# Finishing each residual row in its own tile's turn, and three smaller changes of order, in a two-block transformer kernel on one core

**Trace summary.** The page is one execution under the profiler, slowest core; times in us unless marked ns, Lnnn a source line. Parts: engine busy times, 40 slices in busy tenths (PEclk is TensorE's granted clock), DMA queues, the critical chain, the costliest instruction groups (busy, mean ns, idle before and its releaser), DMA issues.

```text
span 2034.0 us, 28787 instructions
## 1 busy us (share of the span) xinstructions
PE 1925.4 (95%) x11452; PEld 1554.2 (76%) x11452; DVE 1075.4 (53%) x1503; ACT 868.8 (43%) x1203; POOL 603.9 (30%) x254
## 2 busy tenths in 40 slices
PE   5998999999979999979999999999999999999997
PEld 3887777776867888867747888888788778888885
DVE  5123666766256566786985552354525555513543
ACT  4343565666236555453424442344332344423432
POOL 1321011011211111133324343444444334344433
PEclk8999999999989999999999999999999999999999
DMA  8211211221211112122212332232322222323231
GB/s 304 67 63 39 84 53 54 83 74 43 95 48 55 51 53 63 53 79 67 73 42 75 102 95 92 94 104 93 100 87 93 84 93 86 101 93 104 87 100 52
DMA packets 47219, 166.56 MB, mean 82 GB/s; under 512 B 5488, under 2 KB 5744, under 8 KB 47088
## 3 DMA queue, kind: packets, MB, share of 16 engines
q1 hardware_dynamic: 45360, 162.03, 24.3%
q10 hardware_dynamic: 1728, 2.71, 0.4%
HBM read 162.62 MB, written 2.10 MB: 81 GB/s over the span
## 4 chain that ended last, share of the span: by engine, by line
PE 59%; DVE 6%; ACT 2%; issue 1%; POOL 0%; ACTq 0%; DVEq 0%
PE ps L559 19%; PE ps L561 18%; PE ps L560 18%; DVE wS L1968 1%; PE ps L842 1%; ACT sq L1046 1%; DVE wS L1472 1%; DVE hf L1472 1%; DVE X L1478 1%; DVE Alo L1478 0%; DVE acc L1472 0%; PE ps L775 0%; PE ps L857 0%; PE ps L858 0%; PE ps L859 0%
## 5 line engine op out<-in xcount | busy, mean ns | idle before, releaser
L1456 POOL TENSOR_TENSOR wlo<-raw,whi 128x1024 fp32r<-128x1024 f32 x241 | 588.4, 2455 | 1281.1 <-ACT whi L1028 1281.1
L1028 ACT ACTIVATE whi<-raw 128x1024 fp32r<-128x1024 f32 x251 | 258.2, 1055 | 479.2 <-PE ps L561 469.2
L559 PE MATMUL ps<-Ahi,whi 128*128 128x512 f32 (+1 forms) x784 | 312.0, 398 | 21.3 <-DVE Alo L1478 10.1
L561 PE MATMUL ps<-Ahi,wlo 128*128 128x512 f32 (+1 forms) x784 | 307.5, 392 | 0.0
L560 PE MATMUL ps<-Alo,whi 128*128 128x512 f32 (+1 forms) x784 | 307.0, 392 | 0.0
L559 PEld LDWEIGHTS ps<-Ahi,whi 128*128 128x128 f32 x784 | 149.9, 191 | 58.8 <-issue 12.5
L1472 DVE TENSOR_TENSOR ps<-ps,rstd 128x1024 f32<-128x1024 f32 (+1 forms) x60 | 69.7, 1162 | 215.2 <-PE ps L561 179.7
L560 PEld LDWEIGHTS ps<-Alo,whi 128*128 128x128 f32 x784 | 150.2, 192 | 32.1 <-issue 0.5
L561 PEld LDWEIGHTS ps<-Ahi,wlo 128*128 128x128 f32 x784 | 150.1, 191 | 32.0
L1478 DVE SCALAR_TENSOR_TENSOR cv<-ps,vec,cv 128x511 f32<-128x511 f32 (+1 forms) x176 | 131.9, 749 | 70.4 <-ACT cv L1046 65.7
L559 PE MATMUL ps<-Fhi,whi 128*128 128x512 f32 x416 | 163.9, 394 | 3.5 <-DVE Flo L1472 3.5
(11 more groups left out here) (285 smaller groups left out, 3670.2 us busy)
## 6 DMA issues: line engine op xcount, KB each, us to landing
raw<-in_units SPq DMA_DIRECT2D x299, 512.0 KB, 3.5
X<-in_xT SPq DMA_DIRECT2D x4, 512.0 KB, 9.4
out_xT<-X SPq DMA_DIRECT2D x8, 256.0 KB, 2.1
CX<-in_ctxT SPq DMA_DIRECT2D x4, 256.0 KB, 9.8
acc<-in_rope ACTq DMA_DIRECT2D x1, 384.0 KB, 3.1
gmw<-in_gmw ACTq DMA_DIRECT2D x1, 384.0 KB, 3.1
bs<-in_bs ACTq DMA_DIRECT2D x1, 384.0 KB, 3.7
vec<-in_vec ACTq DMA_DIRECT2D x1, 312.5 KB, 4.6
```

Of the source, the lines that this page charges most:

```text
L559: nc.tensor.matmul(out, sh, mh, start=first, stop=False)
L561: return nc.tensor.matmul(out, sl, mh, start=False, stop=last)
L1028: nc.scalar.activation(whi[:, s % CONV, :], raw[:, c % RAW, :], ACT.Copy).then_inc(sem("whi"), 1)
L1456: nc.gpsimd.tensor_tensor(wlo[:, s % CONV, :], raw[:, plan.unit_at[("split", s)] % RAW, :], whi[:, s % CONV, :].bitcast(fp32), ALU.subtrac ...
```

**Old kernel.**

- runs: 2042.78, 2034.82, 2039.76 us; median 2039.76
- profiled execution: 2036.04 us; its span 2034.0 us
- mean granted clock of TensorE: 0.978
- busy: TensorE, its weight load: 95%, 76%
- busy: VectorE, ScalarE, GpSimd: 53%, 43%, 30%

**Computes.**

```python
# first block: layer 0 is latent attention (16 heads), layer 1 gated linear attention (4 heads)
for i in range(2):
    hx = rms_norm(x, norm_g[i]) * (1 + scx) + sx          # ctx likewise
    yc, yx = mla_mixer(hc, hx, ...) if i == 0 else gla_mixer(hc, hx, ...)
    x = x + gx * yx                                       # and ctx = ctx + gc * yc once
x = rms_norm(x, final_g)
# second block
p = rmsnorm(h) @ ev_w_in                                  # state space scan on 256 channels,
h = h + concat(s5_mixer(p[:, :256]), gmlp_mixer(p[:, 256:])) @ ev_w_out
h = h + conv_ffn(rmsnorm(h))                              # ffn0, hidden width 2816
h = h + shortconv_mixer(rmsnorm(h) @ od_w_in) @ od_w_out
h = h + conv_ffn(rmsnorm(h))                              # ffn1
out = rmsnorm(h, final_norm_g)
```

**Modification.** Rows are finished in their own turn: after tile m is waited for (ScalarE) or added (VectorE), the squares, high half, low half and sum of row m follow, where row m-1's stood. Where a PSUM tile holds two rows, both are added first and then both finished. This holds for n1, f1, f2 and the three calls of `feed` (ev to ffn0, dn to mix1, od to ffn1). In mv, `convert` stands ahead of the four evictions of the V tile. The PSUM buffers are: su0 from 3 to 1, ss of f1 from 0 to 2, col from 1 to 0, su1 from 2 to 3; with that su0 waits for row 4 of l1 and no longer for row 7, and sx0 for su1 and no longer for su0. In the last head, the states stand ahead of all tables but one, and the table of 64 between the sums of o3 and normed(3).

```diff
--- before.py
+++ after.py
@@ -266,10 +266,10 @@
         for m in range(4, 8):
             tile(("l1", m), [("resid", RAT["l1"] + m + 1)], ktiles("wout1", m), slots=[(1, 2, 0, 3)[m - 4]])
         for m in range(2):
-            tile(("su", m), [("su", m + 1)], ktiles("ein", m))
+            tile(("su", m), [("su", m + 1)], ktiles("ein", m), slots=[(1, 3)[m]])
             if m == 0:
-                norm("f1")
-                tile("col", [("f_col", 1)])
+                tile(("ss", "f1"), [("n_rs", 2 * NI["f1"] + 1)], slots=[2])
+                tile("col", [("f_col", 1)], slots=[0])
         for w in range(3):
             for j in SX_AT[w]:
                 tile(("sx", j), [("sx", j + 1)])
@@ -1179,9 +1179,7 @@
             pair_high(PAIRS - 1)
             for m in range(8):
                 psum(("l0", m))
-                if m:
-                    squares("n1", both, lambda k: [("resid", k + 1), ("residc", k + 1)], [m - 1])
-            squares("n1", both, lambda k: [("resid", k + 1), ("residc", k + 1)], [7])
+                squares("n1", both, lambda k: [("resid", k + 1), ("residc", k + 1)], [m])
             ac.dma_start(wg[:, :], a["wg"]).then_inc(sem("glc"), 16)
             ac.dma_start(masks[:, :, :], a["masks"]).then_inc(sem("glc"), 16)
             root("n1")
@@ -1309,9 +1307,8 @@
 
             for m in range(8):
                 psum(("l1", m) if m > 3 else ("l1b", m // 2))
-                if m:
-                    gains_and_squares(m - 1)
-            gains_and_squares(7)
+                for k in range(m - 1, m + 1) if m in (1, 3) else [m] * (m > 3):
+                    gains_and_squares(k)
             for t, n in [(gmw, "gmw"), (bs, "bs")]:
                 ac.dma_start(t[tuple([slice(None)] * len(t.shape))], a[n]).then_inc(sem("evc"), 16)
             nc.scalar.preload_act_table_set(LOG_EXP)
@@ -1331,10 +1328,10 @@
                 for j in SX_AT[w]:
                     psum(("sx", j))
                 ps = psum(("mv", w))
+                convert(plan.index[("mv", w)])
                 for t in range(TX):
                     act(mV[:, t, w * 256:(w + 1) * 256], ps[:, t * 256:(t + 1) * 256], ACT.Gelu_apprx_tanh, None,
                         col_rstd[:, 2 * t:2 * t + 1], "mv")
-                convert(plan.index[("mv", w)])
 
             nc.scalar.preload_act_table_set(LOG_EXP)
             for t in range(TX):
@@ -1381,9 +1378,8 @@
 
                 for m in range(8):
                     psum(("evb", m // 2) if end[0] == "ev" and m < 4 else (*end, m))
-                    if m:
-                        ahead(m - 1)
-                ahead(7)
+                    for k in range(m - 1, m + 1) if m == 1 else [m] * (m > 1):
+                        ahead(k)
 
             def ffn(l):
                 for f in range(2):
@@ -1429,8 +1425,7 @@
             for m in range(8):
                 psum(("dn", 1, 1, m))
                 if m:
-                    squares("f2", only, lambda k: [("resid", RAT["f11"] + k + 1)], [m - 1])
-            squares("f2", only, lambda k: [("resid", RAT["f11"] + k + 1)], [7])
+                    squares("f2", only, lambda k: [("resid", RAT["f11"] + k + 1)], [0, 1] if m == 1 else [m])
             root("f2")
 
 
@@ -1665,9 +1660,8 @@
                 resid(("l0", m), m, mod[:, 0, 32 + 2 * m:33 + 2 * m])
                 ps = psum(("l0", m))
                 stt(CX[:, m, :], ps[:, T:N], mod[:, 0, 33 + 2 * m:34 + 2 * m], CX[:, m, :], MUL, ADD, "residc")
-                if m > 1:
-                    sums("n1", [m - 1])
-            sums("n1", [7])
+                if m:
+                    sums("n1", [m])
             ve.wait_ge(sem("n_rs"), 2 * NI["n1"] + 2)
             for k in range(KD):
                 modulated(1, k, Ahi, Alo)
@@ -1865,20 +1859,18 @@
                 diagonal()
                 if final_head:
                     s5_factors()
-                    for b in LEVELS[:3]:
-                        table(b)
                 else:
                     logs(h + 1)
                     start(h + 1)
                 states(h)
                 if final_head:
-                    for b in LEVELS[3:6]:
+                    for b in LEVELS[:6]:
                         table(b)
                 else:
                     ctx_keys(h + 1)
             sums("o3")
+            table(LEVELS[6])
             normed(3)
-            table(LEVELS[6])
 
             def ahead_f1(k):
 
@@ -1892,11 +1884,12 @@
             ve.wait_ge(sem("s5c"), 16 * 3)
             for m in range(0, 2):
                 resid(("l1b", m // 2), m, mod[:, 1, 32 + 2 * m:33 + 2 * m], at=m % 2 * T)
-                if m:
-                    ahead_f1(m - 1)
+            for k in range(2):
+                ahead_f1(k)
             for m in range(2, 4):
                 resid(("l1b", m // 2), m, mod[:, 1, 32 + 2 * m:33 + 2 * m], at=m % 2 * T)
-                ahead_f1(m - 1)
+            for k in range(2, 4):
+                ahead_f1(k)
 
             zr, zi = (sp[:, i, :].rearrange("p (g o) -> p g o", o=1).to_broadcast([P, SG, 32]) for i in (15, 16))
             t0, t1, t2 = (tmp[:, 0, i * 256:(i + 1) * 256].rearrange("p (g o) -> p g o", o=32) for i in range(3))
@@ -1909,12 +1902,11 @@
             stt(lC[:, 1, :, :], t1, -1.0, t2, MUL, SUB, "lZ")
             for m in range(4, 6):
                 resid(("l1", m), m, mod[:, 1, 32 + 2 * m:33 + 2 * m])
-                ahead_f1(m - 1)
+                ahead_f1(m)
 
             for m in range(6, 8):
                 resid(("l1", m), m, mod[:, 1, 32 + 2 * m:33 + 2 * m])
-                ahead_f1(m - 1)
-            ahead_f1(7)
+                ahead_f1(m)
             nsq[0] += 8
             stt(facc[:, T:2 * T], facc[:, 0:T], eps1[:, 0:1], facc[:, T:2 * T], MUL, ADD, "f_sum")
             do(nc.vector.tensor_copy(step.rearrange("p (g t) -> p g t", g=SG), sp[:, 3, :].rearrange("p (g o) -> p g o", o=1).to_broadcast([P, SG, P])))
@@ -2111,9 +2102,8 @@
             ffn(1)
             for m in range(8):
                 resid(("dn", 1, 1, max(m, 1)), m, at=T if m == 1 else 0)
-                if m > 1:
-                    sums("f2", [m - 1])
-            sums("f2", [7])
+                if m:
+                    sums("f2", [m])
             ve.wait_ge(sem("n_rs"), 2 * NI["f2"] + 2)
             for k in range(KD):
                 stt(X[:, k, :], X[:, k, :], v_("final_g2", k), rstd[:, 0:T], MUL, MUL, "out")
```

**Outcome.** The kernel now needs 0.52% less time.

The changed kernel takes 2026.16 us (median of 6 runs, 2020.57 to 2030.24) against 2037.33 for the kernel before (6 runs, 2030.59 to 2042.78): ratio 0.9948, interval 0.9928 to 0.9969. That is 11 us less, between 6 and 15. The forecast was 2025, from 2012 to 2038.

The account below looks back on a forecast made before the run. TensorE's waits and the slow clock behind them bound the kernel; terms summing to -15.1 us took 2036.04 to 2020.9, forecast 2025 since the runs' median lies 3.7 above the profiled execution; range 2012 to 2038.

Parts of the forecast that it names:

- States ahead of tables: Last head: the 3.66 us wait before go and its slow stretch vanish; go 6.5 us earlier, l1b 2.85.
- Rows of l1: In l1: weight waits of 2 to 3 us on m=6 and 2.2 to 4 on m=7; shift -1 at l1's end.
- Rival 1: l1 gives the last head's gain back; shift -3 at su0, 2033 with a further scan collision; chance 0.20.
- su0's buffer: At su0: its 4.63 us wait and about 2.9 us of slow clock go; shift at su0's end -7.5.
- sx0, mv: sx0 waits for the second U, +0.95; mv1 +0.5; mv2 loses its 2.20 us stall and slow stretch, -3.8.
- The scan chain: VectorE's scan before the S5 outputs: one of two collisions with GpSimd's splits goes, -0.85; bounds -1.5 and +2.3.
- rival 3: Splits of mv and mu newly hit VectorE's scan; all six give 2044, deciding from five new collisions; chance 0.05.
- rival 4: mv's and l1's gains return as waits at the S5 outputs, only mix1 counts; -4, 2036; chance 0.05.
- ev: At ev4 the split also stands behind row 1: stall 5 instead of 3.62 us, +1.4, upper bound +2.7.
- mix1 and ffn1: mix1's 2.60 us stall, restart and slow stretch go, -4.9; ffn1's shorter collision goes, -0.9.
- rival 2: At mix1 row 7's low half comes behind the second split, gaining only 0.8; sum -11, 2029; chance 0.08.

Follow-up runs that it names:

- q1_f1late: The changed kernel with l1's rows (norm f1) finished one turn later again, as before; ratio to the kernel before 0.9943.
- p2_slots: The kernel before with only the four PSUM buffers of su0, ss, col and su1 changed; ratio to the kernel before 0.9999.
- p3_head: The kernel before with only the states ahead of the tables and the table of 64 ahead of normed(3); ratio to the kernel before 0.9949.
- s1_no_mv: The changed kernel with mv's order undone, evictions first and splits after them; ratio to the kernel before 0.995.
- p1_feed: The kernel before with only the three feeds' rows (ev to ffn0, ffn0 to mix1, shortconv to ffn1) in their own turn; ratio to the kernel before 0.9955.
- p4_mv: The kernel before with only mv's two splits put ahead of the V evictions; ratio to the kernel before 0.9980.
- q3_eager_ev: The changed kernel with the weight splits of evb and ev put ahead of the rows' work; ratio to the kernel before 0.9934.
- r2_ev_final: The changed kernel with evb's and ev's splits ahead of the rows and sixteen final-norm scalings spread between rows; ratio to the kernel before 0.9937.
- r1_lc_late: The changed kernel with l1's and l1b's splits ahead of the rows and VectorE's factor products moved behind row 7's sum; ratio to the kernel before 0.9892.

**Why the prediction was right.**

*States ahead of tables*: right. Go waits for nothing and runs at full clock; it ends 6.6 us earlier (6.5 predicted), and l1b starts 3.04 us earlier (2.85) behind a wait of 2.80 (about 3). One reading was wrong without harm: the windows of the tables hold one collision with GpSimd (2.1 us), not two, and after has one as well.

*Rows of l1*: right in the waits. m=6 waited 1.90 us (2 to 3), m=7 2.20 (2.2 to 4), and ScalarE's row 4 stood behind the factor products for 6.28. q1_f1late puts the edit's worth at 0.95 us, which is not clear of what two executions differ. Rival 1, by which l1 gives the whole last head back, falls with -7.85 at su0's end, where it had -3.

*su0's buffer*: right in the number (-7.85 at its end, -7.5 predicted), wrong in what was credited. The prediction took 4.63 us and 2.9 of slow clock from the buffer, and after's own waits look like that: l1 ends where it did (-0.15), and the wait and the slow stretch are gone. But p2_slots, with the buffer alone, is worth nothing at sx0, and p3_head, without it, is as early. So the number is in part luck. The end of this stage is row 7 on VectorE; the states and tables move that, and in p2_slots the buffer only decided where TensorE waited for it. What it is worth beside the earlier rows no run shows by itself.

*sx0, mv*: right. sx0 waits 0.85 us; mv1 has one wait of 3.59 for two that summed to 2.37, mv2 none to speak of, and its slow stretch is gone. But s1_no_mv, without the edit, has 1.1 of these 3.7 us too, so the edit's own part is 2.6.

*The scan chain*: the step that failed. "With the splits 2 us earlier one of two collisions goes" was the step, -0.85; measured +1.55. The pair of products did shorten, from 4.44 to 2.89 us, and two other collisions went, but the same shift put GpSimd on two products of 0.2 us, which took 4.57, and on a scan pair, 8.45 against 6.58. The term counted the one pair that its rows showed; over the whole chain the collisions came out 0.9 us dearer. The upper bound, +2.3, was for one collision more; it held. The wait at the S5 outputs did not go: 1.56 and 1.31 us, where before had one of 1.50, each below the 2 us that were to show the prediction wrong. This is rival 3's mechanism with two new collisions instead of the five that it needed, and for mv it is rival 4: s1_no_mv leaves 0.4 us of mv's gain.

The rule of the Trainium skill, "SBUF — State Buffer", section "SBUF: two separate sides", by which a VectorE operation with two SBUF inputs and a GpSimd operation that reads SBUF lock each other out for a whole instruction, is borne out here for scans and for products of 8 columns: a pair of 0.39 us became 4.57, beside two splits of 5.92 us together.

*ev*: right in size, +1.45, and in its wait, 5.24 (about 5). The edit of the feeds is its cause: p1_feed loses the same, and p3_head and p4_mv, with before's order, lose under 0.1. But removing the wait did not give it back: in q3_eager_ev and r2_ev_final the splits that came earlier held VectorE's scalings and sums instead. What the split's place costs without such collisions no run shows.

*mix1 and ffn1*: right. In after's timeline of VectorE row 7's low half is done before the sum that runs beside a split:

```profile
1470.15 1.39 DVE L1473 SCALAR_TENSOR_TENSOR Alo<-X,vec,Ahi 128x512 fp32r<-128x512 f32 x1 [2.04 <-ACT Ahi L1046]
1471.57 2.78 DVE L1467 TENSOR_TENSOR acc<-acc,sq 128x512 f32<-128x512 f32 x1
```

In the earlier trace rows the sum of 2.74 us stood ahead of that low half and TensorE waited 2.60. Now it has no idle time from 1464 to 1484, and rival 2 falls. The 4.46 us at 0.62 are worth 1.7 us and not the prediction's 2.0; in p1_feed the stall with its restarts gives 3.2 and the slow stretch 1.7, so the sum of 4.9 stood.

That the sum is 2 us short is the scan's 2.4. The ends that the terms name add up to -19.1 and -4.4 us; the prediction's -19.5 and +0.1 do not follow from them, so its range was wider on the slow side than its terms. That the median's gain, 11 us, is below 13 is within its interval, and the two paces below are wide enough to make the difference; which of the two did is open.

**What to carry to other kernels.**

When a wait is to be removed, follow what it waits for to the engine that ends the stage, and undo the other edits one by one: here a buffer and the order of weight splits moved waits about, and the order of VectorE's own work moved the end, in the last head and with the factor products of r1_lc_late. A wait cut into several short ones can keep the clock down longer than one long one did. Where GpSimd and VectorE both work in SBUF, a shift of one against the other deals the collisions anew (here the kernels whose whole stage moved, from 2 us later to 10 earlier, kept theirs), so a gain that rests on one collision fewer should get a range of both signs, and every operation of the chain should be held against the splits' new places. When a wait for a weight goes because its split was moved forward, look at what the split then runs beside: at ev that cost as much as the wait.

**What was not expected of the hardware.**

TensorE has two paces at a granted clock of 1.00. In the windows of ffn0 (1110 to 1450) after issued 1459 matmuls and before 1485, 1.8% apart, with nothing waited for. It isn't the code of the stage: ffn0 is the same in before, p2_slots, p3_head and p4_mv, and p3_head has 1459 there and p4_mv 1485; and between 1700 and 1980 p2_slots and p4_mv have 1202 where after and before have 1225. A stretch as long as ffn0 at the slower pace costs 6.8 us, two thirds of the change's gain, and two such stretches would be more than the 10 us between the fastest and the slowest run of after. What sets the pace no run shows, nor whether it changes between executions of one kernel, since each has one profile.
